# Summing the two expert rows of a token inside the expert loop instead of in a stage behind it

## The diff under test

1. x2 is stored to the output array as each tile becomes ready, in the front part.
2. The experts are taken group by group in turn: position n of the loop is expert `n % 4 * 8 + n // 4`. Since a token has one group, the blocks of four successive positions share no token.
3. VectorE multiplies the routing weight of each slot into the hidden row (a `scalar_tensor_tensor` in place of a `tensor_tensor`); the weight of each slot comes out of the router's placing matmul, which has 2 x 47 columns instead of 47.
4. For each expert GpSimd also gathers the present output rows of its tokens (`acc`), adds them to the expert's result rows, and scatters the sum back to the output. The gather waits for the scatter of four positions before. The last expert's sum is done by VectorE straight from PSUM.
5. GpSimd's loop is unrolled, and its copies of index columns are gone. The array of (token, choice) rows, its reload, the final sum and the final store are gone.

```diff
 # SyncE
+            def expert_of(n):
+                return n % NG * EPG + n // NG
...
             for t in range(NT):
...
+                sp_.wait_ge(x2_ready, 2 * t + 2)
+                sp_.dma_start(out_d[t * P:(t + 1) * P, :], x2[:, t, :]).then_inc(x2_stored, 16)
                 sp_.wait_ge(xn_ready, t + 1)
                 sp_.dma_start(xn_d[t * P:(t + 1) * P, :], xn[t % 2]).then_inc(xn_stored[t % 2], 16)
...
-            with sp_.Fori(1, NE // 2) as i:
-                for b in range(2):
+            for n in range(2, NG):
+                for j in range(6):
+                    sp_.wait_ge(e_used, 6 * n + j - 7)
+                    expert_half(expert_of(n - 1 if j >= 4 else n), j, j)
+            with sp_.Fori(1, EPG) as i:
+                for b in range(NG):
                     for j in range(6):
-                        sp_.wait_ge(e_used, 12 * i + (6 * b + j - 7))
-                        expert_half(2 * i + b, j)
+                        sp_.wait_ge(e_used, 6 * NG * i + (6 * b + j - 7))
+                        expert_half(i + EPG * b if j < 4 else i + EPG * (b - 1) if b else i + (NE - EPG - 1), j, j)
...
-            for b in range(2):
-                sp_.wait_ge(y_stored[b], 16 * (NE // 2))
-            for t in range(NT):
-                if t >= 2:
-                    sp_.wait_ge(back_in[t - 2], 16 * TOPK)
-                for k in range(TOPK):
-                    r0 = k * T + t * P
-                    sp_.dma_start(back[TOPK * t + k], y_d[r0:r0 + P, :]).then_inc(back_in[t], 16)

 # GpSimd
-            with pool.Fori(2, NE // 2) as i:
-                for b in range(2):
-                    e = 2 * i + b
-                    pool.wait_ge(e_xps, 2 * e - 2)
-                    gather(e, 4 * i + (2 * b - 7), b, e_x[b])
-                    pool.wait_ge(e_y, e - 3)
-                    scatter(2 * i + (b - 4), 4 * i + (2 * b - 6), b, y_stored[b])
...
+            def gather_x(e):
+                gather(xn_d, idx[:, e % NE:e % NE + 1], xg[e % 2], e_x[e % 2])
+
+            def gather_acc(e):
+                if e >= NG:
+                    pool.wait_ge(y_stored[e % 2], 16 * ((e - NG) // 2 + 1))
+                gather(out_d, idx[:, e:e + 1], acc[e % 2], acc_in[e % 2])
...
+            for e in range(2, NE + 1):
+                pool.wait_ge(e_xps, 2 * e - 2)
+                gather_x(e)
+                d = e - 4
+                if d >= 0:
+                    pool.wait_ge(acc_in[d % 2], 16 * (d // 2 + 1))
+                    pool.wait_ge(e_y, d + 1)
+                    nc.gpsimd.tensor_tensor(yo[d % 2], yo[d % 2], acc[d % 2], ALU.add).then_inc(y_added, 1)
+                    pool.wait_ge(y_added, d + 1)
+                    scatter(idx[:, d:d + 1], d % 2, y_stored[d % 2])
+                    gather_acc(d + 2)

 # ScalarE
-            for t in range(NT):
-                act.wait_ge(out_ready, t + 1)
-                act.dma_start(out_d[t * P:(t + 1) * P, :], x2[:, t, :]).then_inc(out_stored, 16)

 # VectorE
-                V.tensor_tensor(hb, sg, bank[1][:, :], ALU.mult).then_inc(e_hb, 1)
+                V.scalar_tensor_tensor(hb, sg, wslot[:, bass.ds(e - 1, 1)] if not isinstance(e, int) else
+                                       wslot[:, e - 1:e], bank[1][:, :], ALU.mult, ALU.mult).then_inc(e_hb, 1)
...
+            def rows_added():
+                V.tensor_tensor(yo[1][:, 0:BANK], bank[5][:, :], acc[1][:, 0:BANK], ALU.add)
+                return V.tensor_tensor(yo[1][:, BANK:], bank[6][:, :], acc[1][:, BANK:], ALU.add)
...
+            dve.wait_ge(acc_in[1], 8 * NE)
+            rows_added().then_inc(e_y, 1)
...
-            for t in range(NT):
-                dve.wait_ge(back_in[t], 16 * TOPK)
-                for k in range(TOPK):
-                    last = V.scalar_tensor_tensor(x2[:, t, :], back[TOPK * t + k], wts[:, k, t:t + 1], x2[:, t, :],
-                                                  ALU.mult, ALU.add)
```

More of the change, by code:

```diff
@@ L97, in build @@
         xn_d = nc.dram_tensor("xn_scratch", [T, D], F32)[:, :]
-        y_d = nc.dram_tensor("assignment_rows", [TOPK * T, D], F32)[:, :]
         def next_place():
@@ L155, in build @@
         desc_i = sb("desc_i", [P, NE], I32)
+        turns_i = sb("turns_i", [P, NE], I32)
+        turns = sb("turns", [P, NE])
         desc = sb("desc", [P, NE])
         jrow = sb("jrow", [P, NOVF])
-        asg = sb("asg", [P, NBLK], I32)
-        asgc = sb("asgc", [P, 2, 1], I32)
-        asgf = sb("asgf", [P, TOPK, NT])
+        asgf = sb("asgf", [P, NT])
+        wslot = sb("wslot", [P, NBLK])
         wts = sb("wts", [P, TOPK, NT])
@@ L163, in build @@
         idx = sb("idx", [P, NBLK], I32)
-        idxc = sb("idxc", [P, 2, 1], I32)
+        idxc = sb("idxc", [P, 1], I32)
         tokid = sb("tokid", [P, NT], I32)
@@ L227, in build @@
         slot_hots = uc[:, :, :].rearrange("p a b -> p (a b)").rearrange("p (n s) -> p n s", s=P)
-        blk_hots = zAV[:, :, :].rearrange("p t c -> p (t c)")[:, 0:TOPK * NT * NBLK].rearrange(
-            "p (n b) -> p n b", b=NBLK)
+        blk_hots = hT[:, 6:8, :].rearrange("p k t -> p (k t)")[:, 0:TOPK * NT * 2 * NBLK].rearrange(
+            "p (n c b) -> p n c b", c=2, b=NBLK)
         count = sqs[:, 0:P]
         g2b = zAV[:, :, :].rearrange("p t c -> p (t c)")[:, 0:D]
-        back = [ring[:, n // 4, (n % 4) * D:(n % 4 + 1) * D] for n in range(16)]
+        acc = [late[:, b * D:(b + 1) * D] for b in range(2)]
         bank = [ctx.enter_context(nc.psum_tensor(f"bank{i}", [P, BANK], F32)) for i in range(8)]
@@ L342, in build @@
         (xn_scaled, e_xps, e_col, e_xh, e_xT, e_hi, e_lo, e_used, e_sg, e_hb, e_hps, e_hh, e_hT, e_y,
-         turn, o_w, o_x, o_xps, o_xT, o_gu, o_hT, o_down, o_y, o_stored, out_ready,
-         out_stored) = (sem(n) for n in (
+         turn, o_w, o_x, o_xps, o_xT, o_gu, o_hT, o_down, o_y, o_stored, o_acc,
+         y_added) = (sem(n) for n in (
              "xn_scaled", "e_xps", "e_col", "e_xh", "e_xT", "e_hi", "e_lo", "e_used", "e_sg", "e_hb",
              "e_hps", "e_hh", "e_hT", "e_y", "turn", "o_w", "o_x", "o_xps", "o_xT", "o_gu",
-             "o_hT", "o_down", "o_y", "o_stored", "out_ready", "out_stored"))
-        back_in = [sem(f"back_in{t}") for t in range(NT)]
+             "o_hT", "o_down", "o_y", "o_stored", "o_acc", "y_added"))
+        x2_stored = sem("x2_stored")
+        acc_in = [sem(f"acc_in{b}") for b in range(2)]
         block = ctx.enter_context(nc.Block())
@@ L445, in expert_rows, with expert_half @@
                 return w[e] if isinstance(e, int) else w[bass.ds(e, 1)].rearrange("o r c -> (o r) c")
-            def expert_half(e, j):
+            def expert_of(n):
+                return n % NG * EPG + n // NG
+            def expert_half(e, j, m):
                 w, k = ((w_gate, 4), (w_up, 4), (w_down, 2))[j // 2]
-                src = expert_rows(w, e - 1 if j >= 4 else e)
+                src = expert_rows(w, e)
                 h = j % 2
-                m = place(e, j)
                 sp_.dma_start(raw[m].rearrange("p (k n) -> p k n", k=k),
@@ L474, in _ @@
                     for j in range(4):
-                        expert_half(0, j)
+                        expert_half(expert_of(0), j, j)
+                sp_.wait_ge(x2_ready, 2 * t + 2)
+                sp_.dma_start(out_d[t * P:(t + 1) * P, :], x2[:, t, :]).then_inc(x2_stored, 16)
                 sp_.wait_ge(xn_ready, t + 1)
@@ L478, in _ @@
             for j in range(4, 6):
-                expert_half(1, j)
+                expert_half(expert_of(0), j, j)
             for j in range(4):
                 sp_.wait_ge(e_used, nth(0, j))
-                expert_half(1, j)
-            with sp_.Fori(1, NE // 2) as i:
-                for b in range(2):
+                expert_half(expert_of(1), j, j)
+            for n in range(2, NG):
[4 more added lines that the diff above has]
+                for b in range(NG):
                     for j in range(6):
-                        sp_.wait_ge(e_used, 12 * i + (6 * b + j - 7))
-                        expert_half(2 * i + b, j)
+                        sp_.wait_ge(e_used, 6 * NG * i + (6 * b + j - 7))
+                        expert_half(i + EPG * b if j < 4 else i + EPG * (b - 1) if b else i + (NE - EPG - 1), j, j)
             for j in range(4, 6):
                 sp_.wait_ge(e_used, nth(NE - 1, place(NE, j)))
-                expert_half(NE, j)
+                expert_half(NE - 1, j, place(NE, j))
             sp_.wait_ge(e_used, LAST)
@@ L548, in _ @@
             link(nc.gpsimd.iota(desc_i[:], [[-1, NE]], base=NE, channel_multiplier=0))
+            link(nc.gpsimd.iota(turns_i[:], [[1, NG], [NG, EPG]], base=0, channel_multiplier=0))
             nc.gpsimd.memset(vE[CHUNK:P, 0, :], 0.0).then_inc(const_ready, 1)
@@ L616, in _, with gather @@
                 pool.wait_ge(xn_ready, t + 1)
-            pool.wait_ge(slot_ready, 2)
+            pool.wait_ge(slot_ready, 1)
             for b in range(2):
```

(96 more changed lines are left out.)

1 line of the change is left out of this document (removed).

## The computation

```python
x = x + concat([y_a, y_b, y_c]) @ w_out            # "x2" in the kernel
x = x + _hier_moe(_rmsnorm(x, norm2_g), ...)

def _hier_moe(h, wg, bg, we, be, w_gate, w_up, w_down):
    pg = softmax(xt @ wg + bg)
    gw, gi = top_k(pg, 1)                          # one group for a token
    le = take_along_axis((xt @ we + be).reshape(t, N_GROUPS, EXPERTS_PER_GROUP), gi)
    ew, ei = top_k(softmax(le), TOP_K)             # two experts inside it
    ew = ew / sum(ew)
    eid = gi * EXPERTS_PER_GROUP + ei
    cw = gw * ew
    ...
    hb = silu(xb @ w_gate[e]) * (xb @ w_up[e])     # for the rows of expert e
    out = hb @ w_down[e]
    y = segment_sum(out[dest] * cw[:, None], tok)  # two rows are summed for each token
    return y
```

## The kernel as it stood

| what | value |
| --- | --- |
| measured time, median of 3 | 1142.93 us (1140.14 to 1144.25) |
| span of the profiled execution | 1138.2 us |
| TensorE matmul busy | 1027.1 us (90%) |
| VectorE busy | 812.5 us (71%) |
| ScalarE busy | 617.5 us (54%) |
| GpSimd busy | 284.7 us (25%) |
| moved by the queue that SyncE feeds | 235.88 MB |
| moved by GpSimd's queue (gathers and scatters) | 17.03 MB |
| chain that ended last | TensorE 67%, DMA 17%, VectorE 10%, ScalarE 4% |
| two loads of the gate weights, in successive experts, issued at | 871.44 and 889.71 us |

### Its profile

How to read it: one execution, slowest core, us unless ns; L and a number is a source line. 1 busy time by engine, 2 the same in 40 slices (tenths; PEclk the granted TensorE clock), 3 DMA queues, 4 the chain that set the end, 5 groups by cost and what they waited for, 6 DMA issues and landing times.

```text
span 1138.2 us, 13545 instructions
## 1 busy us (share of the span) xinstructions
PE 1027.1 (90%) x4696; PEld 760.1 (67%) x4696; DVE 812.5 (71%) x899; ACT 617.5 (54%) x752; POOL 284.7 (25%) x257
## 2 busy tenths in 40 slices
PE   5999999999997999549999999999999999999940
PEld 3444755555555888537888888878778788787830
DVE  3243738568777554666898988988888888988936
ACT  3021733343543322306778787787877787777820
POOL 4000004224320322121322232334334343333100
PEclk8999999999998999659999999999999999999985
DMA  6702020000004001607999999999999999999938
GB/s 222 237 1 74 1 74 0 1 1 1 1 1 166 37 38 50 247 25 267 363 383 377 375 382 391 385 376 369 385 365 365 389 363 376 382 365 376 369 114 354
DMA packets 118992, 257.52 MB, mean 226 GB/s; under 512 B 19432, under 2 KB 21496, under 8 KB 118960
## 3 DMA queue, kind: packets, MB, share of 16 engines
q1 hardware_dynamic: 107408, 235.88, 56.8%
q0 software_dynamic: 9360, 17.03, 4.0%
q10 hardware_dynamic: 2192, 4.20, 1.0%
HBM read 248.97 MB, written 25.17 MB: 241 GB/s over the span
## 4 chain that ended last, share of the span: by engine, by line
PE 67%; DMA 17%; DVE 10%; ACT 4%; issue 1%; POOL 0%; SPq 0%; POOLq 0%; DVEq 0%; ACTq 0%
PE bank L1775 22%; DMA ring<-in_moe_w_gate_dram 12%; PE bank L1533 10%; PE bank L1785 9%; PE bank L1740 8%; PE bank L1525 7%; DVE w_lo L1280 3%; DMA ring<-assignment_rows 3%; ACT w_hi L887 3%; PE bank L1765 2%; DVE uc L1072 1%; PE bank L1719 1%; DMA g<-in_norm_g_dram 1%; DMA ring<-in_moe_w_up_dram 1%; DVE hT L993 1%
## 5 line engine op out<-in xcount | busy, mean ns | idle before, releaser
L1280 DVE TENSOR_TENSOR w_lo<-ring,w_hi 128x2048 fp32r<-128x2048 f32 x192 | 438.6, 2290 | 68.9 <-ACT w_hi L887 68.1
L887 ACT CAST w_hi<-ring 128x2048 fp32r<-128x2048 f32 x192 | 367.2, 1914 | 117.5 <-DMA ring<-in_moe_w_up_dram 55.2
L1775 PE MATMUL bank<-w_hi,x_hi 128*128 128x512 f32 x512 | 212.0, 414 | 8.0 <-DVE w_lo L1280 6.3
L1775 PE MATMUL bank<-w_hi,x_lo 128*128 128x512 f32 x512 | 202.2, 395 | 0.0
L1775 PE MATMUL bank<-w_lo,x_hi 128*128 128x512 f32 x512 | 201.2, 393 | 0.0
L1533 PE MATMUL bank<-ring,hT 128*128 128x512 f32 (+1 forms) x384 | 142.8, 529 | 1.0 <-ACT zAV L714 1.0
L1775 PEld LDWEIGHTS bank<-w_hi,x_hi 128*128 128x128 f32 x512 | 96.9, 189 | 32.6 <-DVE w_lo L1280 11.5
L1533 PEld LDWEIGHTS bank<-ring,hT 128*128 128x128 f32 x384 | 71.7, 190 | 63.2 <-issue 55.8
L1775 PEld LDWEIGHTS bank<-w_hi,x_lo 128*128 128x128 f32 x512 | 96.8, 189 | 22.0
L1775 PEld LDWEIGHTS bank<-w_lo,x_hi 128*128 128x128 f32 x512 | 97.3, 190 | 17.4
L1525 PE MATMUL bank<-hT,ring 128*128 128x512 f32 x192 | 85.0, 605 | 2.5 <-DVE hT L993 2.5
(11 more groups left out here) (306 smaller groups left out, 1388.3 us busy)
## 6 DMA issues: line engine op xcount, KB each, us to landing
ring<-in_moe_w_gate_dram SPq DMA_DIRECT2D x64, 1024.0 KB, 10.0
ring<-in_moe_w_up_dram SPq DMA_DIRECT2D x64, 1024.0 KB, 10.0
ring<-in_moe_w_down_dram SPq DMA_DIRECT2D x64, 1024.0 KB, 9.9
late<-in_x_dram SPq DMA_DIRECT2D x16, 512.0 KB, 7.4
ring<-assignment_rows SPq DMA_DIRECT2D x16, 512.0 KB, 6.0
ring<-in_w_in_dram SPq DMA_DIRECT2D x3, 2048.0 KB, 12.6
ring<-in_w_out_dram SPq DMA_DIRECT2D x2, 2048.0 KB, 8.3
xn_scratch<-zG SPq DMA_DIRECT2D x8, 512.0 KB, 2.7
```

Of the source, the lines that this page charges most:

```text
L887: nc.scalar.copy(w_hi[m][:, :], raw[m]).then_inc(e_hi, 1)
L1280: V.tensor_tensor(w_lo[m][:, :], raw[m], w_hi[m][:, :].bitcast(F32), ALU.subtract).then_inc(e_lo, 1)
L1775: last = M(bank[bk][:, :], l[b][:, xk], w[j][:, wk], start=(kk == 0 and n == 0), stop=(kk == KD - 1 and n == 2))
```

## On the chip

The kernel now needs 1.6% more time.

| | before | after |
| --- | --- | --- |
| median of 4 | 1143.14 us (1140.14 to 1144.25) | 1158.53 us (1155.91 to 1160.63) |
| ratio after to before | | 1.0157, 95% interval 1.0128 to 1.0186 |
| span of the profiled execution | 1138.2 us | 1158.9 us |
| first matmul of the expert loop starts | 509.1 us | 512.3 us |
| last result rows start to leave PSUM | 1095.4 us | 1143.3 us |

The change made the kernel 1.6% slower. By the last three lines the 20.7 us between the two profiled executions are 3.2 us of later start, plus 44.7 us in the loop, less 27.2 us behind it. The profiled execution was the fastest of its kernel before and the slowest after; the medians differ by 15.4 us, and with the same start and end that leaves 39.4 us for the loop.

A forecast was written before the change was run, and what follows sets the result against it. The loop was taken as bound by TensorE and the DMA engines at once. From 1142.9 us, minus 36 behind the loop, plus 15 for the gather and 2 for the router, gave 1124 us, range 1109 to 1137.

The forecast's parts named there:

- What bounds the loop: Expert loop: bound by TensorE (busy 198 of 200 us) and the DMA engines (share 1.03 at 377 GB/s) at once.
- The price of the gather: Expert loop: gathering present output rows, 8.4 MB at 377 GB/s, is 22 us if fully paid; plus 15 us expected.
- the third that was to be hidden: Expert loop: TensorE's share of the bound and small traffic gaps hide about a third of the gather's 22 us.
- What is removed behind the loop: After the last matmul: reload, sum and store go; two adds, one scatter of about 4 us and its wait remain; minus 36 us.
- The router and the front part: Before the loop: wider placing work costs about 2 us; x2 stores fall where DMA engines are mostly idle.
- GpSimd keeps up: Expert loop: GpSimd gains a 2.3 us gather and 2.4 us add per expert, covered by over 7 us idle before scatters.
- the strongest way to a slower kernel: Expert loop: GpSimd's add slows VectorE and the gather delays weight loads; 41 us in all, about 1150 us; slower: chance 0.04.
- The other part of that sentence: Expert loop: added gather delays weight loads beyond its bytes; with the add's effect, each period grows 1.3 us; slower: chance 0.04.

## Review

### Why the prediction was wrong

The prediction was 1124 us, faster by 19; measured were 1158.5 us against 1143.1, slower by 1.6%. The main cause: the added gather of the tokens' present output rows lengthened the expert loop by 44.7 us, since its rows pile up on half of the 16 DMA engines, and the weight loads wait for the fullest of these. (44.7 us is the difference of two profiled executions; the medians give 39 us.) Taking the gather away brought the changed kernel to 1114.5 us; leaving it in and only placing the tokens of an expert in other partitions, so that the rows fall evenly on the engines, brought it to 1113.4 us, a ratio of 0.976 to the kernel before. So the uneven spread is what turned the gain into a loss. The even placement relieves the two transfers that were there before as well: it took the kernel before from 1139.6 to 1133.8 us. Against that kernel the changed one with even slots is 20.4 us faster. It starts its loop 5.0 us later and is 27.1 us shorter behind it, so by the medians some 2 us are left for the gather's bytes and the adds together, and 10.8 us by the loops of the two profiled executions.

Step by step:

- **What bounds the loop.** It was said to be TensorE and the DMA engines at once. That held: TensorE was busy 198 of 200 us, and the added traffic showed at once. What was missed is that a DMA share of 1.03 at 377 GB/s was not the limit of all 16 engines: with even slots the kernel before moved 387 GB/s, and the changed kernel 393.
- **The price of the gather: the step that failed.** It was put at 8.4 MB at 377 GB/s, 22 us, of which a third would be hidden: 15 us. The loop became 44.7 us longer, and taking the gather out brought 44 us back. Two things were wrong in this term. The bytes were divided by 16 engines, and no row stood behind the third that was to be hidden. Each engine serves fixed partitions (partitions 0 to 63 eight of them, 64 to 127 the other eight), experts have 64 tokens on average in partitions counted from 0, and so the fullest engine carried 252 rows of the 2048 and not 128. At 159 ns a row of 4 KB that is 1.25 us for each expert and transfer, 40 us over 32 experts. By the same estimate nothing of it could be hidden, since the fullest engine already needed 18.3 us for an expert, which is the time that an expert took.
- **What is removed behind the loop.** It was put at 36 us. The reload, sum and store did go, but the part behind the loop went from 42.8 to 15.6 us, which is 27 us. The last scatter took 3.9 us as forecast; then GpSimd's closing DRAIN took 8.1 us, which the kernel before had hidden (5.9 us) beneath the reload. The sum had left it out.
- **The router and the front part.** Forecast 2 us; the first matmul of the loop started 3.2 us later. The kernels with the changed front part started the loop at 508.9 to 512.6 us in their profiled executions, those with the old one at 507.2 to 509.1, so the size is right within the noise. No run takes the router's work and the stores of x2 apart; the stores ran from 372 to 466 us, where the DMA engines were mostly idle, as said.
- **GpSimd keeps up.** Right: it still idled 234 us ahead of its adds. The forecast named the add's effect on VectorE as a part of the strongest way to a slower kernel. The two engines did hold each other up (subtraction 2.49 us on average, 2.29 before; add 3.54 us, 2.38 for a multiplication of the same shape in the front part), which looked like the cause in the trace and was the smaller part, 6 us: without the adds the changed kernel still took 1152.4 us, and the kernel before with such adds took 1142.1 us against 1140.2, within 0.4%. The other part of that sentence, a gather that delays the weight loads by more than its bytes, is what happened, and its 1.3 us for each expert was close to the 1.4 us measured; a slower kernel had been given a chance of 4%. The forecast had no mechanism for that delay.

The Trainium skill states on the page "DMA: Bandwidth & Descriptors", section The descriptor swizzle, which partitions each engine serves in a 128-partition transfer. Single scatters that ran while no weights were loaded agree: one of 105 rows kept 16 engines at work for four rows each and then 9 to 11, one of 50 rows eight engines at most. With the tokens placed evenly by that formula the same 50 rows kept 14 to 16 engines at work. The Trainium skill, on the page "SBUF — State Buffer", section SBUF: two separate sides, has the port pair shared by VectorE and GpSimd as an exclusive lock, also between a VectorE instruction with two inputs in SBUF and a GpSimd instruction that reads SBUF. The trace agrees: an add issued at 803.4 us, while a subtraction ran, ended 2.3 us after that subtraction.

What stays open: the changed kernel with even slots has a loop of 587.2 us where the kernel before with even slots has 576.4 us. The first is the slowest execution of its kernel and the second the fastest, so the true difference may be as small as 2 us. VectorE is busy 197 of 200 us in the changed kernel, so the adds' hold on VectorE may cost it, or the gather's bytes may; no run has even slots without the adds.

### What to carry to other kernels

A DMA share near 1 with GB/s that fell when work was added was here the sign of uneven engines; look at which partitions a gather or scatter really fills before dividing its bytes by 16. Here a few lines that permute the slots turned a change of +1.6% into one of -2.4%, and gave the kernel before 0.5%. A busy engine whose instructions get longer is only a suspect: its idle time may take most of it, and the cheap test is to put the suspected cost alone into the kernel before. When a stage at the end is taken away, look for what was hidden beneath it.

### What the runs showed of the hardware that was not expected

- An indirect transfer over 128 partitions with skipped rows doesn't balance itself: the rows of partitions 0 to 63 go to eight DMA engines and those of 64 to 127 to the other eight, in runs of four partitions. By this split the fullest engine carried 252 of 2048 rows. With 84 and 159 ns, the medians for packets of 2 and 4 KB, this engine's work comes within 0.7% of the loop time in the eight kernels with uneven slots; in four of them, those with the added gather, TensorE had idle time, and in the other four TensorE was full too.
- GpSimd's closing DRAIN was longer with more indirect transfers: 8.0 to 8.1 us after 97 of them in five kernels, 5.4 to 5.9 us after 65 in five others. Taking the 32 added gathers out of the changed kernel brought it from 8.09 to 5.38 us. What it does in that time no run shows.
- A GpSimd add and a VectorE subtraction, both with two inputs in SBUF, ran one after the other where they met. The add took 3.4 to 3.7 us on average in the six kernels that have it in the loop, and 2.38 us at its shortest.
